# Decoder trunk on eight cores: tail pieces of the value projection among light units, value panels in pairs with five light units, gate units, sparse outputs and side loads moved

## What was changed

The order of the loads is changed, and with it the order of the work on every engine. The four tail pieces no longer run in a row: each is followed by two light units, with the first six gate units among them. They write banks 0 to 3 instead of 6, 5, 4 and 7, so the copies that empty the banks of the first stage come in another order, and the engines count the tail as ordinary units (`N_FIRST` now ends before it). The first value panel comes in pairs with five light units after each pair, and three gate units in the last three groups (before: four units, then pairs with seven light units and six gate units). Gate units 9 to 17 instead of 12 to 17 go with the second panel. Twelve instead of eight output units are woven among the keys, and the tiles of the output order are changed: two pairs of the forgetting heads come ahead of the convolution. The side loads hang on every second unit from the first tail piece on.

```diff
--- before.py
+++ after.py
@@ -138,11 +138,11 @@
 
 
 
-GATES_TAIL, GATES_A, GATES_B = 6, 12, 18
+GATES_TAIL, GATES_A, GATES_B = 6, 9, 18
 CMP_OVER = 0.7
-OUT_WOVEN = 8
-
-OUT_ORDER = [*range(CT + HF, KT), *range(CT), *range(CT, CT + HF)]
+OUT_WOVEN = 12
+
+OUT_ORDER = [*range(CT + HF, KT), *range(CT, CT + HF - 2), *range(CT), CT + HF - 2, CT + HF - 1]
 
 OUT_SPLIT = KT - 4
 VISIT_LAG, LAST_LAG = 2, 4
@@ -180,8 +180,6 @@
             wraps = len(units) % NRAW == NRAW - 1
             units += [("ada", (n, half), HALF) for half in ((1, 0) if wraps else (0, 1))]
         units += [("first", (k,), FIRST_W)] + early(k)
-    units += weave(gate(0, GATES_TAIL), early(KT), over=[1.3, 1.0])
-
     def keys(p):
         return [("fk", (p, half, hh), HALF) for half in range(2) for hh in range(2)]
 
@@ -197,8 +195,9 @@
     out = [("out", (i, half), HALF) for i in range(OUT_SPLIT) for half in range(2)]
     light = weave([("cmp", (q,), 4 * CMP_HID) for q in range(16)], [u for j in range(OWN_A) for u in own(j)],
                   over=[CMP_OVER, 1.0])
-    units += panel(0)[:2]
-    units += flat(weave(chunks(panel(0)[2:], 2), chunks(light, 7), chunks(gate(GATES_TAIL, GATES_A), 1)))
+    between = chunks(light[:2 * N_TAIL], 2)
+    units += flat(weave(chunks(early(KT), 1), between, chunks(gate(0, GATES_TAIL), 1)))
+    units += flat(weave(chunks(panel(0), 2), chunks(light[2 * N_TAIL:], 5), 5 * [[]] + chunks(gate(GATES_TAIL, GATES_A), 1)))
     units += spread_own(flat(weave(chunks(panel(1), 2), chunks([u for j in range(OWN_A, OWN_B) for u in own(j)], 4),
                                    chunks(gate(GATES_A, GATES_B), 1))))
     units += flat(weave(chunks([u for p in range(PAIRS) for u in keys(p)], 1),
@@ -233,12 +232,11 @@
 NW = len(WEIGHTS)
 FIRST_AT = [w for w, u in enumerate(WEIGHTS) if LOADS[u][0] == "first"]
 EARLY_AT = [w for w, u in enumerate(WEIGHTS) if LOADS[u][0] == "early"]
-N_FIRST = EARLY_AT[-1] + 1
+N_FIRST = EARLY_AT[NE - N_TAIL - 1] + 1
 
 STEP_W = [[FIRST_AT[k]] + [EARLY_AT[e] for e in range(NE) if EARLY[e][0] == k] for k in range(KT)]
-TAIL_W = [EARLY_AT[e] for e in range(NE) if EARLY[e][0] == KT]
-
-LATE_AFTER, LATE_STEP = 6 * (ADA_PER + 2), 4
+
+LATE_AFTER, LATE_STEP = WEIGHTS[N_FIRST], 2
 
 
 def last_of(kind, of):
@@ -328,6 +326,8 @@
                 at(turn + TAKE + 1 + tap, "conv_tap", tap)
         if j == ZA_PANEL:
             at(turn + TAKE + 4, "conv_y")
+    for e in range(NE - N_TAIL, NE):
+        at(EARLY_AT[e], "early_sum", e)
     for b in range(len(PANELS)):
         at(PANEL_END[b], "panel_out", b)
     at(CMP_END, "hid_stage")
@@ -339,7 +339,7 @@
     kv_at = turn_at(hid + 4)
     at(kv_at, "cmp_kv")
     for i in range(VF_EARLY):
-        at(turn_at(N_FIRST + 1 + 2 * i), "vf_turn", i)
+        at(turn_at(EARLY_AT[-1] + 2 + 2 * i), "vf_turn", i)
     logf = max(PANEL_END[1], OWN3_END) + 1
     cum = turn_at(logf + 4)
     at(logf, "logf")
@@ -547,7 +547,7 @@
 
         def early_bank(e):
 
-            return (6, 5, 4, 7)[EARLY_AT[e] - TAIL_W[0]] if EARLY_AT[e] >= TAIL_W[0] else 7
+            return max(e - (NE - N_TAIL), -1) % 8
 
         def x_bank(s, b):
 
@@ -704,11 +704,11 @@
                     if e == 0:
                         pe.wait_ge(x_std, ST + 1)
                     else:
-                        pe.wait_ge(early_out, max(x for x in range(e) if early_bank(x) == 7) + 1)
-                elif n == 5:
-                    pe.wait_ge(kv_dve, 1)
+                        pe.wait_ge(early_out, e)
+                elif n % 2:
+                    pe.wait_ge(kv_dve, n)
                 else:
-                    pe.wait_ge(kv_act, 1 if n == 6 else 2)
+                    pe.wait_ge(kv_act, n + 1)
                 pe.wait_ge(*lo_of(w))
                 for k in range(k0, k1):
                     cs = slice((k - k0) * P, (k - k0 + 1) * P)
@@ -725,12 +725,13 @@
                 for e in range(NE):
                     if EARLY[e][0] == k:
                         early(e)
-            for e in range(NE - N_TAIL, NE):
-                early(e)
 
             def unit(w):
 
                 kind, where, _ = LOADS[WEIGHTS[w]]
+                if kind == "early":
+                    early(*where)
+                    return
                 if w in S_OF:
                     hi, lo = split(w)
                     pe.wait_ge(*lo_of(w))
@@ -750,7 +751,9 @@
                                        raw(w)[:, n * S:(n + 1) * S], start=True, stop=True)
                 elif kind == "panel":
                     b, k0, step, n = where
-                    if k0 == 0 and b >= 1:
+                    if k0 == 0 and b == 0:
+                        pe.wait_ge(early_out, NE)
+                    elif k0 == 0:
                         pe.wait_ge(panel_act, 2 * b)
                         pe.wait_ge(panel_dve, 2 * b)
                     for k in range(k0, k0 + step):
@@ -764,7 +767,7 @@
                     if k0 == 0:
                         if j == 0:
                             pe.wait_ge(own_hi, KT)
-                            pe.wait_ge(early_out, NE)
+                            pe.wait_ge(kv_act, 2)
                         else:
                             pe.wait_ge(own_staged, j)
                         if j in (U_PANEL, GC_PANEL):
@@ -781,7 +784,8 @@
                 elif kind == "cmp":
                     w1, part = divmod(where[0], 8)
                     if where[0] == 0:
-                        pe.wait_ge(early_out, NE)
+                        pe.wait_ge(kv_act, 4)
+                        pe.wait_ge(kv_dve, 3)
                         pe.wait_ge(pe_set, 1)
                     for i in range(4):
                         a, r = divmod(4 * part + i, CMP_STRIDE)
@@ -962,8 +966,6 @@
                 pe.wait_ge(rows_out, ROW_MIXES.index(i) + 1)
                 pe.transpose(MIX[:, P:2 * P], prob_T[:, 2 * S:], ident).then_inc(mix_mm, 1)
 
-            pe.wait_ge(kv_act, 4)
-            pe.wait_ge(kv_dve, 3)
             pe.wait_ge(shapes_in, 16)
             for w in range(N_FIRST, NW):
                 unit(w)
@@ -1088,20 +1090,12 @@
                     hi_half(w)
                 for i in range(own_mixed_by(k - 1), own_mixed_by(k)):
                     own_mix(i)
-            for w in TAIL_W[:2]:
-                hi_half(w)
-
-            act.wait_ge(unit_used, FIRST_AT[-1] + 1)
-
-            act.wait_ge(t5_out, 16)
-            for m, dst in ((6, kw[:, 0, :]), (4, ks[:, 0, :])):
-                act.activation(dst, bank[m][:, :], ACT.Copy).then_inc(kv_act, 1)
-            for m in (0, 2):
-                act.activation(*by_slot(m), ACT.Copy).then_inc(kv_act, 1)
-            for w in TAIL_W[2:]:
-                hi_half(w)
             for w in ISSUE[N_FIRST - 1]:
                 hi_half(w)
+            act.wait_ge(unit_used, FIRST_AT[-1] + 1)
+            act.wait_ge(t5_out, 16)
+            for dst, src in (by_slot(0), (ks[:, 0, :], bank[4][:, :]), by_slot(2), (kw[:, 0, :], bank[6][:, :])):
+                act.activation(dst, src, ACT.Copy).then_inc(kv_act, 1)
 
             def turned_copy(use, dst, src, scale=1.0):
                 act.wait_ge(turn_mm, use + 1)
@@ -1347,22 +1341,13 @@
                     ada_unit(n_ada[0])
                     n_ada[0] += 1
 
-            for w in TAIL_W[:2]:
+            for w in ISSUE[N_FIRST - 1]:
                 ada_before(WEIGHTS[w])
                 lo_half(w)
             dve.wait_ge(unit_used, FIRST_AT[-1] + 1)
-            dve.tensor_copy(ks[:, 1, :], bank[5][:, :]).then_inc(kv_dve, 1)
-            for m in (1, 3):
-                dve.tensor_copy(*by_slot(m)).then_inc(kv_dve, 1)
+            for dst, src in (by_slot(1), (ks[:, 1, :], bank[5][:, :]), by_slot(3)):
+                dve.tensor_copy(dst, src).then_inc(kv_dve, 1)
             early_sums(KT - 1)
-            for w in TAIL_W[2:]:
-                ada_before(WEIGHTS[w])
-                lo_half(w)
-            for n, e in enumerate(range(NE - N_TAIL, NE)):
-                early_sum(e)
-                for w in ISSUE[N_FIRST - 1][n:n + 1]:
-                    lo_half(w)
-            assert len(ISSUE[N_FIRST - 1]) <= N_TAIL
             dve.wait_ge(shapes_in, 16)
             dve.wait_ge(own_hi, KT)
             dve.tensor_tensor(own3[:, :, :, 1], xo_mix[:, :, :], own3[:, :, :, 0].bitcast(F32),
@@ -1492,6 +1477,8 @@
                             dve.wait_ge(qk_hi_done, 2 * i + n + 1)
                             dve.tensor_tensor(qk_lo[:, k0:k0 + 4, :], bank[2 + n][:, :].rearrange("p (k q) -> p k q", k=4),
                                               qk_hi[:, k0:k0 + 4, :].bitcast(F32), ALU.subtract).then_inc(qk_lo_done, 1)
+                    elif name == "early_sum":
+                        early_sum(i)
                     elif name == "own_take":
                         dve.wait_ge(turn_mm, TURN["own_turn", i] + 1)
                         own_turn(i)
```

(10 more changed lines are left out.)

## The computation

```python
D_MODEL, SEQ, HEAD_DIM = 2048, 512, 128          # float32, one layer
def reference(x, c, w_ada, b_ada, pre_norm, post_norm, w_in, b_forget, conv_w, ..., w_out, rel_bias):
    mod = silu(c) @ w_ada[l] + b_ada[l]                        # 2048 x 6144
    shift, scale, gate = jnp.split(mod, 3, axis=-1)
    h = _rms_norm(x, pre_norm[l]) * (1.0 + scale[:, None]) + shift[:, None]
    proj = h @ w_in[l]
    (u_a, gb_a, gc_a, z_a,                                     # gated convolution, 512 wide
     q_f, k_f, v_f, f_f, z_f,                                  # forgetting attention, 6 heads
     q_n, kc_n, vc_n, ks_n, vs_n, kw_n, vw_n, g_n, z_n) = _split_columns(proj)   # sparse attention, 6 heads, 2 kv heads
    y_a = _short_conv(u_a, gb_a, gc_a, conv_w[l])
    y_f = _forgetting_attention(q_f, k_f, v_f, f_f, b_forget[l])
    # compressed keys/values (32-token blocks, a hidden layer), top-16 block selection
    # (all 8 blocks of this length), and a 512-token window; three gated softmaxes per head
    y_n = _native_sparse_attention(q_n, kc_n, vc_n, ks_n, vs_n, kw_n, vw_n, g_n, ..., rel_bias)
    y = jnp.concatenate([y_a * silu(z_a), y_f * silu(z_f), y_n * silu(z_n)], axis=-1) @ w_out[l]
    return x + gate[:, None] * _rms_norm(y, post_norm[l])
```

## The kernel as it stood

| | us |
|---|---|
| median of 3 runs (lowest to highest) | 506.16 (505.87 to 507.6) |
| the profiled execution: its time | 502.9 |
| its span on the slowest core, of all cores | 501.0, 495.4 to 501.0 |
| TensorE busy, weight loads beside it | 450.7 (90%), 301.0 |
| VectorE, ScalarE busy | 285.3 (57%), 157.7 (31%) |
| DMA | 151.26 MB, mean 302 GB/s |
| granted TensorE clock, mean of each core | 0.976 to 0.986 |

### Profiler output for the unedited kernel

One profiled execution on the slowest core, in us unless ns is written; L12 is line 12 of the kernel. 1 busy time (PEld: TensorE's weight loads), 2 busy tenths in 40 slices (PEclk: granted clock), 3 DMA queues, 4 the chain that ended last, 5 costly groups with the idle time before them and its releaser, 6 DMA issues.

```text
span 501.0 us, 5921 instructions; the slowest of 8 cores (495.4 to 501.0 us)
## 1 busy us (share of the span) xinstructions
PE 450.7 (90%) x2252; PEld 301.0 (60%) x2252; DVE 285.3 (57%) x459; ACT 157.7 (31%) x267; POOL 1.4 (0%) x5
## 2 busy tenths in 40 slices
PE   1868989997997899999898999999998999999984
PEld 0556867876775688565576546787644554556531
DVE  2997798867888876224122555766875444343202
ACT  3654235433534431221011232455531213022002
POOL 0000000000000000000000000000000000000000
PEclk9988999998999899999989899999999999999998
DMA  8999999999999968999999999999799999999993
GB/s 216 322 323 327 316 330 316 290 310 309 309 313 337 319 227 246 290 338 325 323 310 307 337 289 323 328 295 269 221 311 332 341 309 333 327 331 314 291 295 127
DMA packets 46023, 151.26 MB, mean 302 GB/s; under 512 B 5365, under 2 KB 6405, under 8 KB 45484
## 3 DMA queue, kind: packets, MB, share of 16 engines
q1 hardware_dynamic: 45628, 149.56, 93.6%
q10 hardware_dynamic: 336, 1.32, 1.0%
q0 software_dynamic: 32, 0.01, 0.0%
HBM read 150.33 MB, written 0.55 MB: 301 GB/s over the span
## 4 chain that ended last, share of the span: by engine, by line
PE 60%; DMA 21%; DVE 10%; ACT 3%; issue 3%; SPq 2%; DVEq 0%; ACTq 0%
DMA w_raw<-stream 19%; PE bank L780 9%; PE bank L643 7%; PE bank L645 7%; PE bank L644 7%; DVE w_raw L1281 4%; PE bank L801 4%; PE bank L749 3%; PE bank L862 2%; PE bank L864 2%; PE bank L863 2%; PE bank L688 2%; PE bank L791 2%; PE bank L691 2%; DMA rel<-rel_bias 2%
## 5 line engine op out<-in xcount | busy, mean ns | idle before, releaser
L1018 ACT ACTIVATE w_hi<-w_raw 128x512 fp32r<-128x512 f32 (+6 forms) x71 | 58.0, 826 | 139.2 <-DMA w_raw<-stream 120.4
L1221 DVE TENSOR_TENSOR w_lo<-w_raw,w_hi 128x512 fp32r<-128x512 f32 (+6 forms) x71 | 66.0, 939 | 22.5 <-ACT w_hi L1018 21.8
L780 PE MATMUL bank<-w_raw,xo_mix 128*64 128x512 f32 (+2 forms) x288 | 72.0, 564 | 1.8 <-ACT staged L1142 1.8
L688 PE MATMUL bank<-h_hi,w_hi 128*128 128x512 f32 x112 | 33.9, 448 | 18.9 <-ACT h_hi L1075 18.8
L643 PE MATMUL bank<-w_hi,h_hi 128*128 128x512 f32 (+1 forms) x128 | 46.0, 360 | 3.6 <-DVE w_lo L1221 3.6
L645 PE MATMUL bank<-w_hi,h_lo 128*128 128x512 f32 (+1 forms) x128 | 43.7, 341 | 0.0
L644 PE MATMUL bank<-w_lo,h_hi 128*128 128x512 f32 (+1 forms) x128 | 43.7, 341 | 0.0
L1281 DVE CUSTOM_DVE_ANT_0 w_raw<-w_raw,c_bc,cols 128x2048 f32<-128x2048 f32 x16 | 37.6, 2351 | 10.4 <-DMA w_raw<-stream 10.4
L780 PEld LDWEIGHTS bank<-w_raw,xo_mix 128*64 128x64 f32 x288 | 22.0, 138 | 30.5 <-issue 27.2
L1281 DVE CUSTOM_DVE_ANT_0 w_raw<-w_raw,c_bc,b 128x2048 f32<-128x2048 f32 x16 | 38.5, 2406 | 3.2 <-DMA w_raw<-stream 3.2
L688 PEld LDWEIGHTS bank<-h_hi,w_hi 128*128 128x128 f32 x112 | 22.1, 207 | 28.4 <-ACT h_hi L1075 20.2
(11 more groups left out here) (214 smaller groups left out, 633.0 us busy)
## 6 DMA issues: line engine op xcount, KB each, us to landing
w_raw<-stream SPq DMA_DIRECT2D x233, 512.0 KB, 10.8
w_raw<-stream SPq DMA_DIRECT2D x18, 448.0 KB, 12.4
w_raw<-stream SPq DMA_DIRECT2D x18, 256.0 KB, 10.3
x_sb<-x SPq DMA_DIRECT2D x3, 1024.0 KB, 12.7
w_raw<-stream SPq DMA_DIRECT2D x7, 320.0 KB, 11.3
w_raw<-stream SPq DMA_DIRECT2D x8, 274.0 KB, 9.5
w_raw<-stream SPq DMA_DIRECT2D x8, 262.0 KB, 8.2
x_sb<-x ACTq DMA_DIRECT2D x1, 1024.0 KB, 9.1
```

The costliest lines, as they stand in the source:

```text
L688: pe.matmul(bank[m][:, :], hi[:, cs[m]], h_hi[:, k, :], start=k == 0, stop=False)
L780: mm = pe.matmul(dst[rows, 0:n], xo_mix[:, k, 0:OWN], raw(w)[:, ws], start=k < 2, stop=k >= KT - 2)
L1018: act.activation(split(w)[0], raw(w), ACT.Copy).then_inc(hi_done, 1)
L1221: dve.tensor_tensor(lo, raw(w), hi.bitcast(F32), ALU.subtract).then_inc(lo_done, 1)
```

## Forecast, written ahead of the run

The prediction saw the kernel alternate between the weight stream and TensorE, which gives ring slots back slowly. Gross gain 8 us, less 1 us for split groups, gave 506.2 - 7 = 499 us, between 494.5 and 504.5.

## On the chip

Run time went up by 0.97%.

The changed kernel takes 511.9 us (median of 7 runs), the kernel before 506.68 us beside it; the ratio is 1.0097, with a 95% interval of 1.0063 to 1.0131. So it is slower by about 1%, which is 4.9 us (506.68 x 0.0097). One of the seven runs took 550.07 us, with one die at a granted clock near 0.83 against 0.93 to 0.96 in the others; it is left out of the ratio.

A forecast was written before the change was run, and what follows sets the result against it.

The forecast's parts named there:

- three gate units moved there: Gate units, 1.6 us of transfer each, leave the full stretch for 350 to 370 us, where 3.7 us fit; 2 us counted.
- the hole of 180 to 190 us: Tail and first panel units free slots slowly, DMA share 0.42; light units and gates between win 5 of 5.8 us.
- The side loads, moved behind the first stage: About 1.05 MB, 3.4 us, leave the full first stage but take room in the old hole; 1 us counted for TensorE.
- Split units in twelve groups instead of eight: More groups of split units among raw ones, where TensorE has waited for low halves; 1 us taken off the gain.
- The strongest case against the forecast: Low half or early sum late in VectorE's order before twelve groups, 0.9 us each, 11 us: about 509 us; slower 0.08.
- The outputs are worth 0: Four outputs woven earlier change no bytes and the end runs at the stream's pace, so 0.

## Looking back

### Why the prediction was wrong

I forecast 499 us, between 494.5 and 504.5, with 0.84 for faster. Measured are 511.9 us against 506.68, slower by 1.0% (0.6 to 1.3%).

**The main cause** is one low half that comes late. The change moves three gate units to the second value panel, and two gate units now stand in VectorE's order right ahead of the low half with which that panel begins, where none stood before. They take 1.34 us each, TensorE waits 3.8 us instead of 0.2 (core 3), and then works at a granted clock of 0.50 for 3.4 us. With that one low half made ahead of the gate units and nothing else changed, cores at an undisturbed clock (mean over 0.965, no stretch at 0.81) took 491.5 ± 1.1 us instead of 496.3 ± 2.1, the same as the kernel before (491.5 ± 0.8). Cores with stretches at 0.81 gained the same 4.8 us. With the gate units put back, undisturbed cores took 491.1 ± 1.3 us; with the gate units moved alone in the kernel before, such cores went from 491.5 to 494.8 ± 1.8 us. The wait follows the number of gate units ahead of the low half: 0.2 us with none (1.05 in the new order, with the low half made first), 2.3 with one, 3.8 with two.

The main measurement shows the same. From the end of the first value panel to the first key unit its profiles have 84.5 us on all eight cores before and 90.8 to 93.2 us after. With the low half made first, undisturbed cores took 86.5 us. The last 2 us go to two other waits for VectorE in the same stage, 1.8 us instead of 0.5 and 1.4 instead of 0.8, which the gate units put back took away too.

This explains why the kernel is slower, and not the whole miss. Without the late low half the changed kernel stands level with the kernel before, not 7 us under it; the gains of the forecast did not come either.

The Trainium skill (Perfetto Trace Analysis, Tensor Engine Instruction (MATMUL, LD_WEIGHTS)) has VectorE's queue as a strict FIFO. The trace of the changed kernel, run again, agrees: on core 0 the low half starts at 283.45 us, behind the last instruction of the second gate unit, though TensorE had been free since 280.4 us.

Point by point:

- *The loads before the second panel are short of transfer time from 350 to 370 us, so three gate units moved there win 2 us.* Wrong in sign: +3.3 us alone, +5.2 us inside the change. I priced the gate units by their bytes (1.6 us of transfer each) and left out that each is also 1.34 us of VectorE, in the one queue that makes the low halves, so that two in a row hold it for 2.7 us. The stretch from 350 to 370 us did not fill either: it lost 4.1 us on core 3 after, 3.7 before.
- *The light units among the tail pieces fill the hole of 180 to 190 us, and 5 of its 5.8 us are won.* This is the largest term, and it was worth nothing: with the new order alone, cores at an undisturbed clock took 491.8 ± 1.7 us against 491.5. In the changed kernel the hole at 180 to 190 us did fill (share 0.42 to 0.93 or more), and another of 5.6 us opened at 230 to 260 us. With the order alone, on a core at a lowered clock, 2.5 us of the old hole stayed and 5.2 us were lost from 210 to 240 us. As I read it, light units spent early are missing later, when dense panel pairs hold the slots again: TensorE was busy all through those stretches, and the ring carries only 12 units of lead. The gate units taken from there have a part in it too. The order alone also puts one gate unit ahead of the low half that begins the second panel: TensorE waited 2.3 us there, and the stage up to the keys took 85.8 to 87.5 us instead of 84.5, which takes back 1.3 to 3 us of what the order may have won. The changed kernel also has a wait that the kernel before lacks, for the sum that frees the last tail bank: up to 3.5 us when it was run again, none to 2.9 us on the eight cores of the main measurement. In the profile with the order alone no core had that wait, so it does not explain why the order gained nothing there. Inside the changed kernel, how the lost gain divides between that wait and the moved hole was not separated.
- *The side loads, moved behind the first stage, are worth 1 us.* Mis-sized: moved alone in the old order they gained 6.8 us (491.5 to 484.7 ± 1.5). Inside the changed kernel they were worth 1.5 us (497.8 ± 1.0 with them back against 496.3 ± 2.1), which is not clear of noise. As I read it, the old order had idle transfer time for them behind the tail, and the new one had filled it already. So two parts of the change were meant for one hole, and the sum counted it for both. I saw that the bytes "take room in the old hole" but let the order's 5 us stand.
- *Split units in twelve groups instead of eight cost 1 us.* Mis-sized. The strongest case against the forecast, low halves or early sums late in VectorE's order, was the right mechanism, but for another reason and in another size. It was laid to the twelve groups, at 0.9 us each; what came were few but long waits, 3.8 us for one low half, put late by gate units and not by a group more, and up to 3.5 us for one early sum on the cores read.
- *The outputs are worth 0.* This held within the noise: 496.2 ± 1.8 us with them back, 496.3 ± 2.1 with them moved.

By single parts moved alone (the outputs by putting them back) the sum would be −6.8 + 3.3 + 0.3 + 0 = −3.2 us, and the whole is +4.8. So the parts do not add; that they share one hole and one queue is the likely reason.

**What stays open.** In the main measurement the compared runs of the changed kernel had mean clocks of 0.93 to 0.96, in the profile by stretches of 3 to 49 us at 0.81, and the profile of the kernel before had none. In the later runs such stretches came to every kernel: of 112 spans of single cores of the kernel before, 74 were at a mean clock under 0.965. So no part of the change is needed to bring them. That the 4.8 us at an undisturbed clock equal the measured difference of 4.9 us so well is partly luck. The kernel before took 495.4 to 501.0 us on the eight cores of its first profile, at 0.976 to 0.986, and 491.5 us at such clocks later; why is not known. By the slowest core the later runs do not show the changed kernel slower at all: 511.82 us, and 514.78 for the kernel before on the same chip, where the stretches at 0.81 decide. Whether the clock added something in the main measurement, and what else then took it back, was not settled.

### What to carry to other kernels

Price a moved unit on every engine that touches it, in that engine's own order, and not by its bytes alone: look at what stands directly behind it in the queue, above all at the first unit of a stage. After filling a hole in the transfers, look whether it has opened again later: here light units pulled forward into one gained nothing by themselves. When two parts of a change fill the same hole, count it once, and try each alone: here the side loads moved alone, priced at 1 us, gained 6.8 us.

### What the runs showed of the hardware

- A wait of 3.8 us of TensorE was followed by 3.4 us at a granted clock of 0.50, and a wait of 1.05 us at the same place was not. So the wait cost 1.7 us more than its length. After a wait of 2.3 us there, one core's clock fell to 0.50 for 3.3 us and its neighbour's did not.
- Cores had stretches at a granted clock of 0.81, often about 160 us in one piece, and they came in pairs of cores (0 and 1, 2 and 3, and so on), a neighbouring pair running at 0.98. Cores of the kernel before at the lower mean clock took 11 us more than its undisturbed cores in one set of runs and 15 us more in the other. Here four cores of the changed kernel, run again (the other four were at 0.923 to 0.932):

```profile
core 0: 493.5 us, clock 0.982
core 1: 496.7 us, clock 0.978
core 2: 510.2 us, clock 0.940
core 3: 510.7 us, clock 0.942
```

- The Trainium skill (TensorE: Matmul & The Clock Gate, Seeing it yourself) tells of a limiter that takes a whole die to 13/16 of the clock. The level agrees, 0.81; the extent doesn't, since here one pair of a die was at a mean of 0.98 with the other at 0.94: cores 2 and 3 had 0.81 from 414 to 508 us, cores 0 and 1 never. The measurement decides.
